# Fourteen of 32 experts run on 64 slots, with both halves of their operand in one weight load

## What was changed

- After the router, VectorE ranks experts 2 to 30 by their token counts. The fuller 15 take the even places and the emptier 14 the odd places 3, 5, ... 29. Weight chunks are then loaded in that order, from register values.
- An emptier expert has 64 slots. Its `xe_hi` and `hid_hi` hold hi in columns 0 to 63 and lo in columns 64 to 127, so one matmul by `w_hi` gives hi x hi in the upper 64 partitions and lo x hi in the lower ones. The lower half of the PSUM bank is copied to SBUF by ScalarE and added to the upper by one more matmul (`sel_s`, which adds the bias too, or `shift_r`). Gathers and scatters move 64 rows.
- The second pass now follows if an emptier expert has more than 64 tokens or another more than 128.
- Matmuls whose results are not used (`fill`) are issued ahead of some waits of the mixer and the router. `b1` is loaded and split earlier.

```diff
+def fill(b, n):
+    for _ in range(n):
+        nc.tensor.matmul(bank[b][:, 0:P], ident, ident, start=True, stop=True)
...
+            fill(7, 12)
             pe.wait_ge(mask_made, 1)
...
+            fill(4, 6)
             pe.wait_ge(gates_made, 1)
...
+            fill(4, 8)
...
             def table():
+                step(V.scalar_tensor_tensor(key[:, :], cnt, float(E), ex, ALU.mult, ALU.add))
+                sq = [P, N_MID, N_MID]
+                step(V.tensor_tensor(pairs[:, 0:N_MID, 0:N_MID], last(key[:, MID]).to_broadcast(sq),
+                                     mid(key[:, MID]).to_broadcast(sq), ALU.is_gt))
+                step(V.tensor_reduce(rank[:, 0:N_MID], pairs[:, 0:N_MID, 0:N_MID], AX.X, ALU.add))
+                step(V.tensor_scalar(small_at[:, 0:N_MID], rank[:, 0:N_MID], float(N_BIG), None,
+                                     ALU.is_ge))
...
+            def experts_in_order():
...
+                step(V.scalar_tensor_tensor(key[:, MID], small_at[:, 0:N_MID], float(HALF),
+                                            cnt[:, MID], ALU.mult, ALU.add))
+                step(V.tensor_reduce(n_max[:, :], key[:, :], AX.X, ALU.max))
...
+            def expert(k):
+                if 2 <= k < E - 1:
+                    return sp.value_load(order[0:1, k - 2:k - 1], min_val=3, max_val=E - 1)
+                return k + 1
...
             def gather(e, g):
-                token = slot_tab[:, e, 0:1].bitcast(U32)
+                ps = slice(0, HALF if is_small(e, g) else P)
+                token = slot_tab[ps, e, 0:1].bitcast(U32)
...
+            def fold_copy(count, banks, cols):
                 act.wait_ge(chunk_used, count)
+                for b, c in zip(banks, cols):
+                    A_(b1_hl[HALF:P, c:c + 512], bank[b][HALF:P, :], ACT.Copy).then_inc(fold_made, 1)
...
+            def x_small(g, par, i):
+                dve.wait_ge(xt_hi_made, g * 2 + i + 1)
+                V.tensor_tensor(xe_hi[par][:, 4 * i:4 * i + 4, HALF:P],
+                                bank[XT].rearrange("p (k s) -> p k s", k=4)[:, :, 0:HALF],
+                                f(xe_hi[par][:, 4 * i:4 * i + 4, 0:HALF]), ALU.subtract
+                                ).then_inc(xt_lo_made, 1)
...
             def products(count, parts, outs, xh, xl, k0, first, last, small):
...
+                s = HALF if small else P
                 pe.wait_ge(hi_done, count)
                 for i in range(2):
                     for n in range(2):
                         cols = slice(512 * n, 512 * n + 512)
-                        MM(outs[n], xh[:, k0 + i, :], wh[:, i, cols], start=(first and i == 0), stop=False)
-                        MM(outs[n], xl[:, k0 + i, :], wh[:, i, cols], start=False, stop=False)
+                        MM(outs[n], xh[:, k0 + i, :], wh[:, i, cols], start=(first and i == 0),
+                           stop=(small and last and i == 1), skip_group_check=small)
+                        if not small:
+                            MM(outs[n], xl[:, k0 + i, :], wh[:, i, cols], start=False, stop=False)
                 pe.wait_ge(lo_done, count)
                 for i in range(2):
                     for n in range(2):
                         cols = slice(512 * n, 512 * n + 512)
-                        ins = MM(outs[n], xh[:, k0 + i, :], wl[:, i, cols], start=False,
-                                 stop=(last and i == 1))
+                        ins = MM(outs[n][0:s, :], xh[:, k0 + i, 0:s], wl[:, i, cols], start=False,
+                                 stop=(last and i == 1 and not small), skip_group_check=small)
                 ins.then_inc(chunk_used, 1)
...
+            def fold_y(i):
+                pe.wait_ge(fold_made, folds(i, 2) * 2)
+                for n in range(2):
+                    ins = MM(bank[Y0 + n][0:HALF, :], shift_r[:, :], b1_hl[:, D * n:D * n + 512],
+                             start=False, stop=True, skip_group_check=True)
+                ins.then_inc(fold_ps, 1)
...
             def iteration(e, g, pair, par, last, this=None, following=None, before=None):
...
+            for i in range(4):
+                sp.dma_start(b1_raw[E * i:E * i + E, :], b1[:, :]).then_inc(b1_loaded, 16)
             for m in range(5, LOW_SLOTS):
                 expert0_chunk(m)
```

More of the change, by code:

```diff
@@ L63 @@
 LIMIT = 7.0
+HALF = P // 2
+MID = slice(2, E - 1)
+N_MID = E - 3
+N_BIG = 15
 GLU_TOP = ALPHA * LIMIT / (1.0 + math.exp(-ALPHA * LIMIT))
@@ L263, in build @@
     rms2 = small("rms2", TT)
-    b2_sb = at("b2_sb", [3 * E, D], F32, off); off += 4096
+    b2_sb = at("b2_sb", [3 * E, D], F32, off)
+    pairs = at("pairs", [P, E, E], F32, off); off += 4096
     assert off <= R + 14464, off - R
+    off = R
+    sel_s = small("sel_s", HALF, F32R)
+    shift_r = small("shift_r", HALF, F32R)
+    sel_at = small("sel_at", E)
+    where_at = small("where_at", E)
+    small_at = small("small_at", E)
+    expert_at = small("expert_at", E)
+    key = small("key", E)
+    rank = small("rank", E)
+    row_id = small("row_id", 1)
+    row_on = small("row_on", 1)
+    order = small("order", E, U32)
+    assert off <= R + 2048
     y_sb = [at(f"y_sb{i}", [P, D], F32, F + 4096 * i) for i in range(2)]
@@ L320, in build @@
         router_loaded, b1_loaded = map(sem, ("router_loaded", "b1_loaded"))
-        acc_stored = [sem(f"acc_stored_{i}") for i in range(2)]
+        acc_stored = sem("acc_stored")
+        fold_made = sem("fold_made")
         u_stored = [sem(f"u_stored_{i}") for i in range(2)]
@@ L590, in build, with is_small, folds @@
         FIN_BANK = (0, 2, 6, 4)
+        def is_small(e, g):
+            return g < E and e % 2 == 1 and 3 <= e < E - 2
+        def folds(i, kind):
+            return i * 3 + (kind - 2)
         def later(g):
@@ L631, in moe_sync @@
                 sp.wait_ge(acc_made, t + 1)
-                sp.dma_start(acc_dram[t * P:(t + 1) * P, :], h[:, t, :]).then_inc(acc_stored[t // 2], 16)
+                sp.dma_start(acc_dram[t * P:(t + 1) * P, :], h[:, t, :]).then_inc(acc_stored, 16)
+            sp.wait_ge(acc_stored, 64)
             for i in range(2):
-                sp.wait_ge(acc_stored[i], 32)
                 first_load(LOW_SLOTS + i)
-            for m in range(EARLY, PER_EXPERT):
+            for m in range(EARLY, PER_EXPERT - 2):
@@ L637, in moe_sync @@
                 second_load(sp, m)
[L639 to L646, removed]
@@ L649, in moe_sync, with rows @@
+            def rows(first, base, ms):
+                before, this = expert(first - 1), expert(first)
+                for k in range(first, E):
+                    following = expert(k + 1)
+                    row(k, before, this, following, base, ms)
+                    before, this = this, following
+                    ms = range(PER_EXPERT)
+            sp.wait_ge(table_made, 2)
+            rows(1, 0, range(PER_EXPERT - 2, PER_EXPERT))
             sp.wait_ge(count_made, 1)
@@ L653, in moe_sync @@
                     with sp.If(most > b * P):
-                        rounds(0, b * E)
+                        rows(0, b * E, range(PER_EXPERT))
             sp.wait_ge(moe_over, 1)
@@ L719, in a_pass @@
                     load_table(0)
-                    for i in range(2):
-                        pool.wait_ge(acc_stored[i], 32)
+                    pool.wait_ge(acc_stored, 64)
                 for e in range(E - 1):
@@ L763, in gated, with hid_part, outputs @@
                     act.wait_ge(table_made, 1)
-                A_(sig[:, :], bank[GLU[half]], ACT.Silu, scale=ALPHA).then_inc(sig_made, 1)
-            def hid_part(g, half):
+                A_(sig[ps, :], bank[GLU[half]][ps, :], ACT.Silu, scale=ALPHA).then_inc(sig_made, 1)
+            def hid_part(g, half, small=False):
                 act.wait_ge(hid_t_ps, g * 2 + half + 1)
[L768 to L772, removed]
+                if small:
+                    A_(hid_hi[half][:, :, 0:HALF], bank[HT].rearrange(
+                        "p (f s) -> p f s", f=4)[:, :, 0:HALF], ACT.Copy).then_inc(hid_hi_made, 1)
+                else:
+                    A_(hid_hi[half][:, :, :].rearrange("p f s -> p (f s)"), bank[HT], ACT.Copy
+                       ).then_inc(hid_hi_made, 1)
+            def outputs(e, g, par, count, small=None):
+                ps = slice(0, HALF if small is not None else P)
+                if small is not None:
+                    act.wait_ge(fold_ps, folds(small, 2))
+                else:
+                    act.wait_ge(chunk_used, count)
                 if later(g):
@@ L821, in a_pass @@
                 high(2, base)
[L822 to L826, removed]
+                if first:
+                    iteration(0, 0, 0, False)
+                    iteration(1, 1, 1, False)
+                    iteration(2, 2, 0, False, following=1)
+                    iteration(3, 3, 1, False, this=1)
+                    with act.Fori(2, PAIRS - 1) as i:
```

(149 more changed lines are left out.)

193 lines of the change are left out of this document (137 added, 56 removed).

## The program it belongs to

```python
logits = xt @ w_router + b_router
top_val, top_idx = lax.top_k(logits, TOP_K)
gate = softmax(top_val)
# for every expert e, on the tokens that chose it:
hid = clamped_swiglu(xb @ w1[e] + b1[e])     # w1: 1024 x 2048
y   = hid @ w2[e] + b2[e]                    # w2: 1024 x 1024
out = segment_sum(y * gate, token)
```

## The kernel as it stood

| what | value |
|---|---|
| time, median of 3 | 1453.38 us (1453.08 to 1454.88) |
| profiled execution: time, span | 1454.95 us, 1452.9 us |
| TensorE, VectorE, ScalarE, GpSimd busy | 96%, 83%, 68%, 12% of the span |
| mean DMA rate | 322 GB/s |
| granted clock, whole span | 0.982 |
| weight chunks loaded | 399 of 1024 KB |

### Profiler output for the unedited kernel

How to read it: one execution, slowest core, us unless ns; L and a number is a source line. 1 busy time by engine, 2 the same in 40 slices (tenths; PEclk the granted TensorE clock), 3 DMA queues, 4 the chain that set the end, 5 groups by cost and what they waited for, 6 DMA issues and landing times.

```text
span 1452.9 us, 19652 instructions
## 1 busy us (share of the span) xinstructions
PE 1398.9 (96%) x6638; PEld 1151.0 (79%) x6638; DVE 1199.9 (83%) x1025; ACT 995.1 (68%) x935; POOL 179.1 (12%) x116
## 2 busy tenths in 40 slices
PE   5999898799999999999999999999999999999995
PEld 3778786688888888888888888888888888888884
DVE  5476354889998999999988999999899988999886
ACT  5335634267777777777777777777777777777773
POOL 0000120261111111111111111111111111111001
PEclk9999998599999999999999999999999999999998
DMA  7311314599999999999999999999999999999953
GB/s 306 118 58 59 110 58 148 171 361 406 407 404 379 388 380 386 383 384 381 383 386 381 380 382 379 386 384 385 377 383 387 376 379 389 376 385 383 387 182 136
DMA packets 74853, 467.63 MB, mean 322 GB/s; under 512 B 9765, under 2 KB 11854, under 8 KB 24126
## 3 DMA queue, kind: packets, MB, share of 16 engines
q1 hardware_dynamic: 65198, 434.01, 75.9%
q0 software_dynamic: 9616, 33.13, 8.6%
HBM read 443.73 MB, written 23.38 MB: 322 GB/s over the span
## 4 chain that ended last, share of the span: by engine, by line
PE 92%; ACT 3%; DVE 3%; DMA 1%; issue 1%; POOL 0%; SPq 0%; DVEq 0%; ACTq 0%
PE psum L1056 24%; PE psum L1057 24%; PE psum L1062 24%; PE psum L1071 2%; PE psum L1092 2%; PE psum L1100 2%; PE psum L1828 2%; PE psum L1830 2%; PE psum L1829 2%; PE psum L1818 1%; PE psum L1820 1%; PE psum L1819 1%; PE psum L1941 1%; PE psum L1915 1%; DMA b_raw<-b 1%
## 5 line engine op out<-in xcount | busy, mean ns | idle before, releaser
L613 DVE TENSOR_TENSOR w_lo<-ring,w_hi 128x2048 fp32r<-128x2048 f32 x384 | 876.3, 2289 | 114.3 <-ACT w_hi L604 113.9
L604 ACT ACTIVATE w_hi<-ring 128x2048 fp32r<-128x2048 f32 x384 | 735.7, 1916 | 144.0 <-PE psum L1062 144.0
L1056 PE MATMUL psum<-w_hi,xe_hi 128*128 128x512 f32 x1024 | 407.1, 398 | 2.7 <-issue 2.7
L1057 PE MATMUL psum<-w_hi,xe_lo 128*128 128x512 f32 x1024 | 401.3, 392 | 0.0
L1062 PE MATMUL psum<-w_lo,xe_hi 128*128 128x512 f32 x1024 | 275.1, 390 | 0.2 <-DVE w_lo L613 0.2
L1056 PEld LDWEIGHTS psum<-w_hi,xe_hi 128*128 128x128 f32 x1024 | 192.8, 188 | 43.8 <-issue 3.0
L1062 PEld LDWEIGHTS psum<-w_lo,xe_hi 128*128 128x128 f32 x1024 | 192.2, 188 | 41.9 <-DVE w_lo L613 0.6
L1057 PEld LDWEIGHTS psum<-w_hi,xe_lo 128*128 128x128 f32 x1024 | 193.0, 188 | 40.3
L1056 PE MATMUL psum<-w_hi,hid_hi 128*128 128x512 f32 x512 | 205.7, 402 | 1.4 <-DVE hid_lo L897 1.4
L1057 PE MATMUL psum<-w_hi,hid_lo 128*128 128x512 f32 x512 | 200.0, 391 | 0.0
L692 POOL DMA_INDIRECT acc_dram<-y_sb,slot_tab x31 | 57.4, 1850 | 953.1 <-ACT y_sb L778 953.1
(11 more groups left out here) (270 smaller groups left out, 1299.1 us busy)
## 6 DMA issues: line engine op xcount, KB each, us to landing
ring<-stream SPq DMA_DIRECT2D x399, 1024.0 KB, 7.7
acc_dram<-h SPq DMA_DIRECT2D x5, 512.0 KB, 9.9
h<-x SPq DMA_DIRECT2D x1, 2048.0 KB, 7.7
u_dram<-u SPq DMA_DIRECT2D x4, 512.0 KB, 5.7
fin<-acc_dram SPq DMA_DIRECT2D x4, 512.0 KB, 6.6
y<-fin SPq DMA_DIRECT2D x4, 512.0 KB, 2.6
bias_flipped<-band_dram SPq DMA_DIRECT2D x1, 1024.0 KB
b_raw<-b SPq DMA_DIRECT2D x4, 256.0 KB, 7.2
```

The costliest lines, as they stand in the source:

```text
L604: nc.scalar.activation(w_hi[parts][:, :], ring[ringslot][:, :], ACT.Copy).then_inc(hi_done, 1)
L613: nc.vector.tensor_tensor(w_lo[parts][:, :], ring[ringslot][:, :], w_hi[parts][:, :].bitcast(F32), ALU.subtract).then_inc(lo_done, 1)
L1056: MM(outs[n], xh[:, k0 + i, :], wh[:, i, cols], start=(first and i == 0), stop=False)
L1057: MM(outs[n], xl[:, k0 + i, :], wh[:, i, cols], start=False, stop=False)
```

## Timing with the edit

The edit saved 5.3% of the run time.

The kernel takes 1378.51 us (median of 4, 1377.24 to 1380.27), against 1453.23 us before: a ratio of 0.947, 95% interval 0.945 to 0.949, 75 us less. The profiled execution took 1379.58 us, its span 1377.8 us.

The account below looks back on a forecast made before the run. The prediction took transfers at 408 GB/s to bound a pair of experts, VectorE right behind. From 1453 us it took 64 us (14 pairs at 4.6 us) and 8 us in the router: about 1381, likeliest 1380 us, range 1350 to 1412 us.

Parts of the forecast that it names:

- The pair's time: Among the experts: a pair of a fuller and an emptier expert takes 66 us, fold waits included.
- The forecast gain of 4.6 us a pair: Among the experts: 70.6 us a pair before becomes 66 us; over 14 pairs 64 us gained.
- The reason for these 66 us: Among the experts: TensorE, needing about 61 us a pair, gives way to the transfers, with VectorE right behind.
- a ceiling of 408 GB/s: Transfers among the experts: the fastest stretch's 408 GB/s, if that is the ceiling, makes a pair take 65.5 us.
- the fold waits: Among the experts: contained in the 66 us a pair, costing little as long as TensorE has slack.
- 61 to 63 us: Work for a pair: TensorE would need about 61 us, VectorE 63 us with overlap.
- TensorE's sum: Emptier expert: 48 of 144 matmuls go, 6 fold matmuls come, at 0.23 us each some 9.7 us off TensorE.
- the 65.5 us: A pair's transfers: 27.2 MB less 0.5 MB for half gathers and scatters, at 408 GB/s.
- The start: Router: filled waits keep the clock higher and the bias leaves VectorE's path, against the ranking; 8 us gained.
- the ranking behind the first expert's operand: Router: the ranking counts against the gain, but most of it lies behind that operand; inside the estimated 8 us.
- The second pass, named as the way to a slower kernel: After the experts: an emptier expert above 64 tokens adds 32 experts at some 35 us, about 2,510 us; slower 0.05.

## Review

### Why the prediction was right, and where it was not

**The cause.** The gain is TensorE's work on the 14 emptier experts: one matmul by `w_hi` does hi and lo at once, which takes 48 of 144 matmuls away. With just these issued again the kernel took 1491.07 us, against 1378.51 us with the change and 1453.23 us before. Half gathers, the order of the experts and the early start bring nothing that would outweigh the folds (the copies of the lower halves by ScalarE and the matmuls that add them). By the same run these cost 2.9 us for a pair of a fuller and an emptier expert: with the 48 matmuls back the pair took 74.14 us, against 71.28 us before.

**The pair's time was right: 66 us forecast, 66.14 us measured.** The forecast gain of 4.6 us a pair is 5.14 us in fact, because the pair before was read as 70.6 us, from 34 splits counted in 100 us, and took 71.28 us by the distance of its scatters. Over the 14 emptier experts that is 71.8 us instead of 64 us.

**The reason for these 66 us failed.** The prediction put the transfers as what TensorE gives way to, at a ceiling of 408 GB/s. With every load of a weight chunk cut in half from the second expert's last chunks on, the kernel took 1378.71 us and the pair 66.14 us, unchanged: no load was waited for. That the number came out all the same is luck. What holds the pair is that TensorE idles 3.8 us of it, nearly all in the emptier expert, while ScalarE and VectorE split chunks and ScalarE copies for the folds. The prediction let the fold waits cost little as long as TensorE has slack; they are 3.0 of the 3.8 us. In an emptier expert's chunk TensorE needs 8 matmuls, 1.8 us at 0.23 us each, and the splits alone take 1.91 us on ScalarE and 2.29 us on VectorE. In a fuller expert's chunk it is the other way round, 12 matmuls or 2.8 us, but only three split buffers stand between the engines, so they can't work far ahead. The prediction averaged the two kinds over a pair, and by the average TensorE and VectorE would each need 61 to 63 us. Taken one by one they come closer, as an estimate: half of VectorE's 62.57 us of work in a pair, 31.3 us, for the emptier expert, and the 35.64 us that an expert took before for the fuller one, are 66.9 us.

Relief of one engine alone didn't free the pair. With VectorE's low parts for the emptier experts made over half the columns it took 65.33 us, and TensorE's longest wait in it, 2.16 us, ended at ScalarE's copies; with these copies left out it took 64.67 us as long as loads kept up, and the longest wait, 1.34 us, ended at VectorE. With both splits and the loads halved it took 63.06 us, and the kernel 1335.53 us; TensorE was then busy 61.4 us of the pair. ScalarE's splits alone were not made lighter, so the shares of the two engines are not shown.

One term of TensorE's sum was too large, without effect on the time: six fold matmuls were counted as added for an emptier expert, but four of them also add the bias and stand for four bias matmuls of before. So 46 matmuls are gone, not 42.

**The ceiling itself is real, and close behind.** With the fold copies left out ScalarE waited for loads in the later pairs, at 405 GB/s and 66.3 us a pair. That is near the 65.5 us that the prediction had worked out (26.7 MB at 408 GB/s are 65.4 us). So two limits lie within 0.2 us of each other, and a faster split comes up against the second one: with VectorE's low parts halved, landing already took longer and longer, from 14.3 us (400 to 500 us) to 22.1 us (1150 to 1250 us).

**The start was oversized: 8 us forecast, 2.1 us measured at the first scatter.** The first expert's matmuls did begin 7.9 us earlier (281.50 against 289.35 us), half of it by the matmuls that fill waits: without them they began at 285.54 us. The 8 us were an estimate with no sum behind it, and the prediction had put the ranking behind the first expert's operand and taken it as nearly free. It lies on VectorE, which also makes the first low parts: the ranking with the table takes 5.2 us from 281.6 us on and the order of the experts 6.3 us from 291.1 us on. Right behind these VectorE made the low part for which TensorE waited 4.66 us, its only wait from the first expert's first matmul to the first scatter:

```profile
299.91 2.07 PE L1254 MATMUL psum<-w_lo,xe_hi 128*128 128x512 f32 x4 [4.66 <-DVE w_lo L694]
```

Of the 7.9 us 5.7 us went back before the first scatter. That the ranking is what took them is read from this trace; no run left the ranking out. After the last scatter another 1.2 us were gained that the prediction had not counted; no run shows from what.

So the total came out within 2 us of the 1380 us forecast by luck: the experts gave 7.8 us more than forecast, the start 5.9 us less and the end 1.2 us more, and that the sum agreed proved none of its reasons. The second pass, named as the way to a slower kernel, didn't happen: the trace has one scatter for each of experts 0 to 30.

### What to carry to other kernels

Where two kinds of work alternate and the buffers between engines are short, take the bound of each kind by itself and add (66.9 us by that estimate here, 66.14 us measured): an average over both hides that one engine leads here and another there. A transfer time that grows from issue to landing (7.7 to 14.5 us here) while nobody waits says how near the next limit is; halving the transfers tells whether it binds already. Read a period from the distance of an instruction that occurs once in it, not from a count in a window.

### What the runs showed of the hardware

- Half the partitions saved nothing on VectorE (677 against 678 ns) and ScalarE (585 against 581 ns); half the columns did (414 ns on VectorE against 686 ns for its 128x512 form `xe_lo`, 385 against 600 ns on ScalarE). In the groups by form of the kernel after, from 400 to 1290 us:

```profile
L1053 DVE TENSOR_SCALAR lin<-psum 64x512 f32<-64x512 f32 x28 | 18.9, 677 | 0.0
...
L1053 DVE TENSOR_SCALAR lin<-psum 128x512 f32<-128x512 f32 x26 | 17.6, 678 | 0.0
...
L885 ACT ACTIVATE sig<-psum 64x512 f32<-64x512 f32 x28 | 16.4, 585 | 0.4
...
L885 ACT ACTIVATE sig<-psum 128x512 f32<-128x512 f32 x26 | 15.1, 581 | 0.0
...
L1040 DVE TENSOR_TENSOR xe_hi<-psum,xe_hi 128x256 fp32r<-128x256 f32 x26 | 10.8, 414 | 0.0
...
L863 ACT ACTIVATE xe_hi<-psum 128x512 fp32r<-128x512 f32 x28 | 16.8, 600 | 19.8 <-PE psum L1300 19.7
...
L863 ACT ACTIVATE xe_hi<-psum 128x256 fp32r<-128x256 f32 x26 | 10.0, 385 | 29.9 <-PE psum L1300 29.9
```

  An expert with 64 slots is therefore no cheaper in the steps that have its tokens in partitions. The Trainium skill, page "VectorE: DVE Perf Modes", section "Why `tensor_reduce` can't reduce along partition axis", says that VectorE streams along the free dimension and that each partition is a lane of its own; the 677 and 678 ns agree.
- A matmul with 64 columns of weights took 393 ns in the profile, as one with 128 did (390 to 403 ns). Only its weight load was shorter, 134 against 188 ns.
- With the fold copies left out, the transfers (loads, gathers and scatters together) held 405 GB/s on average; slices of 34.4 us on the page of the profile after reach 415 to 420 GB/s. The weight loads alone, 25.2 MB in a pair of 66.14 us, are some 380 GB/s. The Trainium skill, page "DMA: Bandwidth & Descriptors", section "Where 436 GB/s comes from", gives about 358 GB/s for one core's share of HBM as what binds loads from there, and 435 GB/s for the fabric. This core went above the first in all pairs of the kernel after, so here the measurement decides.
- The clock can fall within the experts. With VectorE's low parts halved, after a wait of TensorE of 2.17 us that ended at 810.85 us, the granted clock from 810 to 820 us was 0.83, a mix of its two levels, 1.2 and 2.4 GHz: groups of four matmuls took 1.90 us, against 1.17 us ahead of the wait, and from 815.45 us on single ones started 0.23 us apart again. In the kernel after, the wait of 1.5 us at the same place left the clock at 1.00 in all 14 pairs, and even the 2.2 us cost it only in 5 of 14.
